# Reversing the order of the row tiles in three prompt attentions of a two-layer decoder step

## The chip, the cores and the metric

The kernel runs on one core of a Trainium2 chip. The metric is the device time of one execution in microseconds (us); below, the median of three runs. Engines are named as in the profile: PE (TensorE, with PEld for its weight loads), DVE (VectorE), ACT (ScalarE), POOL (GpSimd) and SP (the queue that issues most DMAs).

## What is computed

One inference step of two layers for a prompt of 1024 rows and eight samples of four rows. The change touches only the prompt's three attentions. NSA (layer 0) adds three branches per row: compressed blocks, all earlier keys ("sel"), and a window of 512 keys ("win"). Diff and DSA (layer 1) are causal over all earlier keys; DSA keeps 256 of them by a score. Cut to the parts that matter:

```python
s = jnp.einsum('btghd,bngd->btghn', qg, kc) * scale            # NSA, compressed (32 blocks)
mask_w = (dlt >= 0) & (dlt < NSA_WINDOW)                       # NSA, window of 512
o = g[..., 0:1] * o_c + g[..., 1:2] * o_s + g[..., 2:3] * o_w
...
mask = (k_pos[None, :] <= qp[:, None])                         # diff: two softmax maps
attn = p[..., 0, :] - lam * p[..., 1, :]
...
top_s, top_i = lax.top_k(score, n_sel)                         # DSA: 256 keys of all earlier ones
o = jnp.einsum('btghn,btngd->btghd', p.astype(kvs.dtype), kvs[:, :, :, 1])
```

## The kernel before

All three attentions are run by one function, `attend_pairs`. The caller gives it a list of jobs in the order in which they are to be done. The 1024 prompt rows form 8 row tiles of 128; tile i sees (i + 1) x 128 keys, so tile 0 is the shortest and tile 7 the longest. A job is one branch of one tile for some heads; a job over more than 512 keys is split into a part of 512 and a remainder, and these parts' sums are joined by a few small DVE operations on a "lift" (L1328 to L1353). Jobs are cut into **units** of about 1024 score columns in two halves: four heads at a time when the keys are 128, two when they are 256, one when they are 384 or 512. NSA has 77 units (8 of them "compressed", 32 keys wide), diff and DSA 38 each.

A unit goes through these steps: scores and mask on PE (L1259, L1267) into one of two PSUM pairs; the row maximum on DVE (L1313); exponentials on ACT, one instruction per head and half (L1394); scaling by the reciprocal sum on DVE (NSA and DSA L1419, or L1416 for units of at most 256 keys; diff L1578 and L1581, or L1575 and L1576); transposes on PE (L1282), whose results are copied to SBUF by ACT (L1239; in NSA every fourth copy is DVE's); and the values on PE (L1425, L1548, L1585), which add into a bank of the tile. When a tile's last unit has been added, DVE closes it (L1553, L1589, L1719).

The order is written out by hand, one loop per engine, software-pipelined over iterations t:

```python
for t in range(U + LAG + 1):          # PE; LAG = 7
    if t < U:
        scores(t)
    if 0 <= t - LAG < U:
        turn(t - LAG)
    if t - LAG - 1 >= 0:
        add(t - LAG - 1)
```

DVE does in iteration t the maximum of unit t, the reciprocals of a job that ended with unit t - 1, the scaling of unit t - 6, a close, and in DSA one step of `between`: the search for the 256 best keys of the sample rows (`top_mask`, L1757), 33 steps in all. ACT does the exponentials of unit t and the copies of unit t - 7. Scores of unit t wait for the exponentials of unit t - 2, because there are two PSUM pairs. The first 7 iterations have no transposes, the last 8 no scores. Each attention is a block of its own, with a barrier ahead and behind.

Sums of tile i stand in bank 6 or 7, by i % 2, and the first values of tile i wait for the close of tile i - 2.

Of the kernel before, what the change touches and what calls it, by code (L numbers as in the profile page):

```python
# [15 lines left out]
P = 128  # L16
D = 1024
KT = D // P
SEQ = 1024
# [1135 lines left out]
def attend_pairs(k, name, jobs, values, close, scale, maps=False, dve_copies=None, between=None):  # L1155
# [6 lines left out]

    nc = k.nc
    LAG, SLOTS, PIECES = 7, 9, 6
    units, last_of = [], []
    for d, jb in enumerate(jobs):
        for a, (k0, kn) in enumerate(parts_of(jb["n"])):
# [4 lines left out]
    U = len(units)  # L1172
# [13 lines left out]
    ends = {u: tiles[u] for u in range(U) if u == U - 1 or tiles[u + 1] != tiles[u]}  # L1186

    def copies_to(c, dve):
        return sum(1 for x in range(c) if on_dve(x) == dve)

    with ExitStack() as st:
# [15 lines left out]
        closed = k.sem(st, f"{name}_closed")  # L1207
# [15 lines left out]
        def scores_of(u):  # L1223

            un = units[u]
            v = k.pair[u % 2][:, :].rearrange("p (g m) -> p g m", g=2)[:, :, 0:len(un["xs"]) * un["kn"]]
            return v.rearrange("p g (x n) -> p g x n", n=un["kn"])
# [19 lines left out]
        with nc.Block() as block:  # L1247
            @block.tensor
            def _(pe):
                begun = set()  # L1250

                def scores(u):
                    un = units[u]
                    jb, n, nx = jobs[un["job"]], un["kn"], len(un["xs"])
                    if u >= 2:
                        pe.wait_ge(exped, u - 1)
                    for x, xj in enumerate(un["xs"]):
                        for g in range(2):
                            last = pe.matmul(k.pair[u % 2][:, g * 512 + x * n:g * 512 + (x + 1) * n], jb["q"](g, jb["js"][xj]),  # L1259
                                             jb["keys"](g, jb["js"][xj])[:, un["k0"]:un["k0"] + n], start=x == 0, stop=False, skip_group_check=True)  # L1260
                    for at, ap in jb["masks"]:
                        lo, hi = max(at, un["k0"]), min(at + ap.shape[1], un["k0"] + n)
                        if lo >= hi:
                            continue
                        for g in range(2):
                            m = ap[:, lo - at:hi - at]
                            last = pe.matmul(scores_of(u)[:, g, :, lo - un["k0"]:hi - un["k0"]], k.identb[:, :],  # L1267
                                             m.unsqueeze(1).to_broadcast([P, nx, hi - lo]), start=False, stop=True, skip_group_check=True)
                    last.then_inc(scored, 1)

                def turn(u):
                    pe.wait_ge(scaled, u + 1)
                    un = units[u]
                    for c in range(pieces_from[u], pieces_to[u]):
                        if c >= 2:
                            pe.wait_ge(copied[on_dve(c - 2)], copies_to(c - 1, on_dve(c - 2)))
                        for i, (g, x, y) in enumerate(pieces[c][1]):
                            if small(un):
                                col = g * P
                            else:  # L1280
                                col = (g * len(un["xs"]) + x) * un["kn"] + y * P
                            last = pe.transpose(k.bank[4 + c % 2][:, i * P:(i + 1) * P], p_sb[:, u % SLOTS, col:col + P], k.const("ident"))  # L1282
                        last.then_inc(turned, 1)

                def add(u):
                    un = units[u]
                    jb = jobs[un["job"]]
                    i = jb["tile"]
                    await_copies(pe, pieces_to[u])
                    if i >= 2:  # L1290
                        pe.wait_ge(closed, i - 1)
                    for c in range(pieces_from[u], pieces_to[u]):
                        for b, (g, x, y) in enumerate(pieces[c][1]):
                            last = values(pe, jb, k.bank[6 + i % 2], g, jb["js"][un["xs"][x]], un["k0"] // P + y,
                                          pT[:, c % PIECES, b * P:(b + 1) * P], (i, g) not in begun)
                            begun.add((i, g))
                    last.then_inc(summed, 1)

                for t in range(U + LAG + 1):
# [7 lines that stand above are left out]
            @block.vector  # L1307
            def _(dve):
# [46 lines left out]
                for t in range(U + LAG + 1):  # L1355
                    if t < U:
                        maximum(t)
                        if t in last_of:
                            differences(last_of.index(t))
                    if t - 1 in last_of:  # L1360
                        factors(last_of.index(t - 1))
                    if 0 <= t - LAG + 1 < U:
                        u = t - LAG + 1
                        scale(dve, slot_of(u), of_unit(rs, u)).then_inc(scaled, 1)
                    if 0 <= t - LAG < U:
                        for c in range(pieces_from[t - LAG], pieces_to[t - LAG]):
                            if on_dve(c):
                                copy_piece(dve, c)
                    if t - LAG - 2 in ends:
                        u = t - LAG - 2  # L1370
                        dve.wait_ge(summed, u + 1)
                        close(dve, ends[u], k.bank[6 + ends[u] % 2]).then_inc(closed, 1)
                    if between is not None:
                        next(between, None)
                dve.wait_ge(summed, U)
                close(dve, ends[U - 1], k.bank[6 + ends[U - 1] % 2]).then_inc(closed, 1)
                if between is not None:
                    for _ in between:
                        pass
# [82 lines left out]
def nsa_prompt(k):  # L1462
# [3 lines left out]
    with ExitStack() as st:  # L1466
# [58 lines left out]
                            dve.tensor_copy(vcd[a * NCP:(a + 1) * NCP, g, a * HD:(a + 1) * HD], k.bank[1][0:NCP, g * HD:(g + 1) * HD])  # L1525

        jobs = []
        for i in range(SEQ // P):
            i0 = max(0, i - WIN // P)
            own = (i - i0) * P  # L1530
            q = lambda g, j, i=i: k.qT[rows_of(g), j, i * P:(i + 1) * P]
            gates = k.gates[:, i, :].rearrange("p (g j k) -> p g j k", g=2, k=3)
            for branch, name, first, masks in (
                    (1, "sel", 0, [(i * P, k.mask("causal"))]),
                    (2, "win", i0, ([(0, k.mask("win_low"))] if i >= WIN // P else []) + [(own, k.mask("causal"))])):
                n = (i + 1 - first) * P
                for js in jobs_of(n):
                    jobs.append(dict(n=n, tile=i, js=js, branch=branch, first=first, name=name, masks=masks, q=q,
                                     gate=gates[:, :, js[0]:js[-1] + 1, branch],
                                     keys=lambda g, j, name=name, first=first, i=i: k.kT[name][rows_of(g), first * P:(i + 1) * P]))  # L1540
            jobs.append(dict(n=NCP, tile=i, js=range(4), branch=0, masks=[(0, k.mask("cmp_mask")[:, i * NCP:(i + 1) * NCP])], q=q,
                             gate=gates[:, :, :, 0], keys=lambda g, j: kc[rows_of(g), :]))
# [15 lines left out]
def diff_prompt(k):  # L1558

    nc = k.nc  # L1560
    with ExitStack() as st:
        out = k.sb(st, "diff_out", [P, SEQ // P, 512])
        jobs = []
        for i in range(SEQ // P):
            n = (i + 1) * P
            for js in jobs_of(n):
                jobs.append(dict(n=n, tile=i, js=js, masks=[(i * P, k.mask("causal"))],
                                 q=lambda m, h, i=i: k.qT[rows_of(m), h, i * P:(i + 1) * P],
                                 keys=lambda m, h, n=n: k.kT[f"dk{h // 2}"][rows_of(m), 0:n]))
# [131 lines left out]
def dsa_prompt(k):  # L1701

    with ExitStack() as st:
        starts = [index_start(i) for i in range(SEQ // P)]
        sel = k.sel
        jobs = []
        for i in range(SEQ // P):
            n = (i + 1) * P
            for js in jobs_of(n):
                jobs.append(dict(n=n, tile=i, js=js, masks=[(0, sel[:, starts[i]:starts[i] + n])],  # L1710
                                 q=lambda g, j, i=i: k.q2T[rows_of(g), j, i * P:(i + 1) * P],
                                 keys=lambda g, j, n=n: k.kT["dsa"][rows_of(g), 0:n]))

        def values(pe, jb, o, g, j, y, w, start):
            return add_values(pe, o, g, j, k.v["dsa"][:, y, :], w, start)

        def close(dve, i, o):
            z = k.mix[:, 4:8, i * P:(i + 1) * P]
            return dve.tensor_tensor(z, o[:, :].rearrange("p (j q) -> p j q", j=4), z, ALU.mult)  # L1719
# [998 lines left out]
```

## Time and profile before

| what | us |
|---|---|
| median of 3 runs (2242.57 to 2244.8) | 2243.43 |
| the profiled execution | 2245.1 |
| its span, first to last instruction | 2243.3 |
| PE busy / DVE busy / ACT busy | 1819.1 / 1207.8 / 647.8 |

The profile is one execution. Its span lies inside its time, the 1.8 us between them lie around it. Busy times of different engines overlap, so they don't add up to the span.

### The profile page before, as it was taken

The numbers are of one execution on the slowest core, as the hardware profiler recorded it, in microseconds if no ns is written. First come the engines' busy times: TensorE is split into PE (matmuls) and PEld (weight loads), VectorE is DVE, ScalarE is ACT, GpSimd is POOL, SyncE is SP. The second block draws the span as 40 slices with busy tenths as digits, with TensorE's granted clock in tenths as the row PEclk, the third lists the DMA queues.
The fourth block names the chain that finished last, engine by engine and source line by source line (L and its number), as shares of the span: only waits on it lengthen the run. The fifth ranks groups of instructions, "written<-read, shape, count | busy, mean of one in ns | idle before, by whom it ended". The sixth has DMA issues, their size and how long they took to land. (4 is left out here: it accounts for less than half of the span.)

```text
span 2243.3 us, 29201 instructions
## 1 busy us (share of the span) xinstructions
PE 1819.1 (81%) x11598; PEld 1271.3 (57%) x11609; DVE 1207.8 (54%) x2392; ACT 647.8 (29%) x1596; POOL 210.7 (9%) x202
## 2 busy tenths in 40 slices
PE   4799996769999666796999977978867666787698
PEld 2699994246666444574766644544543334544376
DVE  2421005547777662444123999945975999332355
ACT  3411213545666112103011000005643443322211
POOL 1232210000000431000011000000011000232000
PEclk9799997659999888798999999989978898898799
DMA  7311113500000664411111101000011000586331
GB/s 262 122 69 60 39 39 119 188 3 1 1 1 1 243 264 188 153 57 60 46 44 44 47 20 39 32 8 1 1 29 47 1 1 1 204 358 249 128 143 50
DMA packets 36164, 188.53 MB, mean 84 GB/s; under 512 B 5916, under 2 KB 6013, under 8 KB 19452
## 3 DMA queue, kind: packets, MB, share of 16 engines
q0 software_dynamic: 17296, 102.82, 11.8%
q1 hardware_dynamic: 18734, 83.84, 10.2%
q8 instruction: 93, 1.52, 0.3%
q14 instruction: 41, 0.34, 0.0%
HBM read 171.69 MB, written 19.12 MB: 85 GB/s over the span
## 5 line engine op out<-in xcount | busy, mean ns | idle before, releaser
L819 PE MATMUL banks<-hT,w_in 128*128 128x352 f32 x864 | 264.0, 465 | 39.9 <-DVE qdT L891 18.8
L819 PEld LDWEIGHTS banks<-hT,w_in 128*128 128x128 f32 x864 | 163.7, 192 | 138.3 <-DVE qdT L891 21.1
L2589 PE MATMUL banks<-w_out_parts,mix_parts 128*128 128x512 f32 (+1 forms) x864 | 203.1, 398 | 12.0 <-DVE w_out_parts L2603 8.8
L2589 PEld LDWEIGHTS banks<-w_out_parts,mix_parts 128*128 128x128 f32 (+1 forms) x864 | 158.4, 184 | 58.2 <-issue 11.2
L1394 ACT ACTIVATE nsa_p<-banks,nsa_negmax 128x512 f32<-128x512 f32 (+3 forms) x192 | 104.2, 555 | 94.5 <-DVE nsa_negmax L1313 94.5
L814 PE MATMUL banks<-hT_rest,w_in_high 128*128 128x352 f32 x384 | 124.5, 324 | 0.0
L814 PE MATMUL banks<-hT_high,w_in_rest 128*128 128x352 f32 x384 | 124.3, 324 | 0.0
L814 PE MATMUL banks<-hT_high,w_in_high 128*128 128x352 f32 x384 | 124.2, 324 | 0.0
L943 ACT ACTIVATE mix<-banks 128x352 f32<-128x352 f32 x48 | 22.0, 466 | 348.5 <-PE banks L819 228.5
L1313 DVE TENSOR_REDUCE nsa_negmax<-banks 128x2 f32<-128x1024 f32 (+4 forms) x77 | 84.7, 1100 | 70.4 <-PE banks L1267 60.2
L816 PE MATMUL banks<-w_in,hT 128*128 128x256 f32 (+3 forms) x576 | 117.7, 359 | 1.3 <-PEq L575 1.3
L816 PEld LDWEIGHTS banks<-w_in,hT 128*128 128x128 f32 (+1 forms) x576 | 94.7, 185 | 19.1 <-issue 5.3
L1757 DVE TENSOR_SCALAR_CACHE_REDUCE dsa_mask<-mix,prompt_top_bits 128x384 bf16<-128x384 f32 (+2 forms) x102 | 90.5, 942 | 0.6
L1282 PE MATMUL banks<-cf,nsa_p 128*128 128x128 f32 x544 | 76.8, 281 | 15.9 <-ACT nsa_pT L1239 13.2
L1282 PE MATMUL banks<-cf,dsa_p 128*128 128x128 f32 x288 | 42.0, 291 | 56.7 <-ACT dsa_pT L1239 55.8
L1394 ACT ACTIVATE dsa_p<-banks,dsa_negmax 128x512 f32<-128x512 f32 (+3 forms) x96 | 54.7, 580 | 114.1 <-DVE dsa_negmax L1313 114.1
L1922 PE MATMUL banks<-cf,l_ring 128*128 128x128 f32 x384 | 63.3, 305 | 22.1 <-DMA l_ring<-in_diff_k_cache,rows 8.2
L1757 DVE TENSOR_SCALAR_CACHE_REDUCE dsa_mask<-prompt_top_upper,prompt_top_bits 128x384 bf16<-128x384 bf16 (+2 forms) x90 | 80.3, 941 | 0.9 <-DVE kv_rows L874 0.3
L1282 PEld LDWEIGHTS banks<-cf,nsa_p 128*128 128x128 f32 x544 | 59.7, 144 | 36.1 <-issue 20.3
L891 DVE TENSOR_SCALAR qT<-banks 128x352 f32<-128x352 f32 x12 | 6.3, 525 | 133.1 <-PE banks L814 133.1
L809 PE MATMUL banks<-w_in_high,hT_high 128*128 128x264 f32 (+1 forms) x216 | 64.8, 300 | 16.1 <-DVE hT_rest L845 16.1
L1282 PEld LDWEIGHTS banks<-cf,dsa_p 128*128 128x128 f32 x288 | 33.2, 149 | 72.5 <-issue 44.3
(546 smaller groups left out, 3594.8 us busy)
## 6 DMA issues: line engine op xcount, KB each, us to landing
w_in<-in_w_in SPq DMA_DIRECT2D x24, 1056.0 KB, 4.9
ada_w<-in_ada SPq DMA_DIRECT2D x24, 1024.0 KB, 5.3
w_out<-in_l_w_out SPq DMA_DIRECT2D x8, 1024.0 KB, 5.0
x_in<-in_x_prompt SPq DMA_DIRECT2D x2, 2048.0 KB, 24.5
nsa_ring<-in_state_l_win_kv POOLq DMA_DIRECT2D x8, 512.0 KB, 5.9
x_after<-in_x_prompt SPq DMA_DIRECT2D x1, 4096.0 KB, 15.6
x_mid<-x_after SPq DMA_DIRECT2D x8, 512.0 KB
x_after<-x_mid SPq DMA_DIRECT2D x1, 4096.0 KB, 15.9
```

The lines of the kernel that those rows point to most:

```text
L809: last = pe.matmul(bank[0:rows, 0:n], lhs, rhs, start=a == 0 and x == 0, stop=a == KT - 1 and x == 2)
L814: last = pe.matmul(bank[:, 0:cn], lhs, rhs, start=a == 0 and x == 0, stop=a == KT - 1 and x == 2)
L816: last = pe.matmul(bank[0:rows, 0:n], k.hT[:, a, r0:r0 + rows], w[:, j % slots, a, 0:n], start=(a == 0), stop=(a == KT - 1))
L819: last = pe.matmul(bank[:, 0:cn], w[:, j % slots, a, m * P:(m + 1) * P], k.hT[:, a, c0:c0 + cn], start=(a == 0), stop=(a == KT - 1))
L891: last = dve.tensor_scalar(q[:, what + m, c0:c0 + cn], bank[:, 0:cn], SCALE, None, ALU.mult)
L943: act.activation(k.mix[:, what + m, c0:c0 + cn], k.bank[i % 4][:, 0:cn], ACT.Silu).then_inc(free[i % 4], 1)
L1282: last = pe.transpose(k.bank[4 + c % 2][:, i * P:(i + 1) * P], p_sb[:, u % SLOTS, col:col + P], k.const("ident"))
L1313: last = dve.tensor_reduce(of_unit(nm, u), scores_of(u), X, ALU.max, negate=True)
L1394: last = act.activation(slot_of(u)[:, g, x], scores_of(u)[:, g, x], ACT.Exp, bias=of_unit(nm, u)[:, g, x:x + 1], accum_out=of_unit(rs, u)[ ...
L1757: last = dve.tensor_scalar(m, v, threshold(j), None, op, ALU.add, accum_out=seen[:, j:j + 1])
L1922: last = pe.transpose(o[:, j * P:(j + 1) * P], ring.run[:, g % ring.slots, c % 2 * 4 + j, k_col[m]:k_col[m] + P], k.const("ident"))
L2589: last = pe.matmul(k.bank[u % 4][0:n, :], lhs, rhs, start=a == 0 and x == 0, stop=a == KT - 1 and x == 2)
```

## The change

The three loops that build the jobs run over the tiles from 7 down to 0. Within a tile nothing changes: NSA still has "sel", "win" and then the compressed job. Since bank and close order followed the tile's number, the helper now numbers the tiles by their turn in the list.

```diff
     nc = k.nc
     LAG, SLOTS, PIECES = 7, 9, 6
+
+    turn_of = {}
+    for jb in jobs:
+        turn_of.setdefault(jb["tile"], len(turn_of))
+    sum_bank = lambda i: k.bank[6 + turn_of[i] % 2]
...
-                    if i >= 2:
-                        pe.wait_ge(closed, i - 1)
+                    if turn_of[i] >= 2:
+                        pe.wait_ge(closed, turn_of[i] - 1)
                     for c in range(pieces_from[u], pieces_to[u]):
                         for b, (g, x, y) in enumerate(pieces[c][1]):
-                            last = values(pe, jb, k.bank[6 + i % 2], g, jb["js"][un["xs"][x]], un["k0"] // P + y,
+                            last = values(pe, jb, sum_bank(i), g, jb["js"][un["xs"][x]], un["k0"] // P + y,
...
-                        close(dve, ends[u], k.bank[6 + ends[u] % 2]).then_inc(closed, 1)
+                        close(dve, ends[u], sum_bank(ends[u])).then_inc(closed, 1)
...
-        for i in range(SEQ // P):
+        for i in reversed(range(SEQ // P)):
             i0 = max(0, i - WIN // P)
...
-        for i in range(SEQ // P):
+        for i in reversed(range(SEQ // P)):
             n = (i + 1) * P
```

The last pair of lines stands twice, in `diff_prompt` and `dsa_prompt`. The new lines move the later ones of the file down by 5, so L1259 of before is L1264 of the change.

Three places show what moves. The first is PE at the start of the NSA block: the scores (out into `banks0` and `banks1`, from keys and `qT`) and masks (`identb`) of the first units, before:

```order
L1259 MATMUL banks0<-sel_T,qT 128x128 x8
L1267 MATMUL banks0<-cb,identb 128x512 x2
L1259 MATMUL banks1<-win_T,qT 128x128 x8
L1267 MATMUL banks1<-cb,identb 128x512 x2
L1259 MATMUL banks0<-kc_T,qT 128x32 x8
L1267 MATMUL banks0<-cb,identb 128x128 x2
L1259 MATMUL banks1<-sel_T,qT 128x256 x4
```

and now the same place in the change, up to the first transposes (`nsa_p` into `banks2`):

```order
L1264 MATMUL banks0<-sel_T,qT 128x512 x2
L1272 MATMUL banks0<-cb,identb 128x128 x2
L1264 MATMUL banks1<-sel_T,qT 128x512 x2
L1272 MATMUL banks1<-cb,identb 128x128 x2
L1287 MATMUL banks2<-cf,nsa_p 128x128 x8
```

Units of 128, 32 and 256 keys have given way to units of 512 in the fill; before, the fill has two units of 128, one compressed and four of 256. The second place is ACT at the end of the NSA block, exponentials (L1394, L1388 for the compressed unit) and copies (`nsa_pT`), before:

```order
L1394 ACTIVATE nsa_p,nsa_sum<-banks0,nsa_negmax 128x512 x2
L1239 ACTIVATE nsa_pT<-banks2 128x512
L1394 ACTIVATE nsa_p,nsa_sum<-banks1,nsa_negmax 128x128 x8
L1405 ACTIVATE nsa_lift<-nsa_lift 128x16
L1239 ACTIVATE nsa_pT<-banks2 128x512 x2
L1388 ACTIVATE nsa_p<-nsa_p 128x256
L1239 ACTIVATE nsa_pT<-banks2 128x512 x10
```

and now:

```order
L1399 ACTIVATE nsa_p,nsa_sum<-banks0,nsa_negmax 128x256 x4
L1244 ACTIVATE nsa_pT<-banks2 128x512
L1244 ACTIVATE nsa_pT<-banks2 128x256
L1393 ACTIVATE nsa_p<-nsa_p 128x256
L1244 ACTIVATE nsa_pT<-banks2 128x256
L1399 ACTIVATE nsa_p,nsa_sum<-banks0,nsa_negmax 128x128 x8
L1244 ACTIVATE nsa_pT<-banks2 128x512
L1244 ACTIVATE nsa_pT<-banks2 128x256
L1399 ACTIVATE nsa_p,nsa_sum<-banks1,nsa_negmax 128x128 x8
L1393 ACTIVATE nsa_p<-nsa_p 128x256
L1244 ACTIVATE nsa_pT<-banks2 128x512 x6
```

The units of tile 1 (256) and tile 0 (two of 128, one compressed) now end the list, with the copies of older units between them. The third place is DVE at the end of the diff block, from the last maximum (`diff_negmax`) on, before:

```order
L1313 TENSOR_REDUCE diff_negmax<-banks1 128x2
L1328 TENSOR_TENSOR diff_least<-diff_negmax 128x4
L1329 TENSOR_TENSOR diff_lift<-diff_least,diff_negmax 128x8
L1578 TENSOR_SCALAR diff_p<-diff_p,diff_sum 128x512
L1581 SCALAR_TENSOR_TENSOR diff_p<-diff_p,diff_sum 128x512
L1341 TENSOR_TENSOR diff_sum<-diff_sum,diff_lift 128x8
L1342 TENSOR_TENSOR diff_least<-diff_sum 128x4
```

and now, from the last maximum on and then the last scalings and closes:

```order
L1318 TENSOR_REDUCE diff_negmax<-banks1 128x8
L1351 RECIPROCAL diff_sum<-diff_sum 128x8
L1354 TENSOR_SCALAR diff_sum<-diff_sum,lam 128x4
L1583 TENSOR_SCALAR diff_p<-diff_p,diff_sum 128x384
L1586 SCALAR_TENSOR_TENSOR diff_p<-diff_p,diff_sum 128x384
...
L1580 TENSOR_TENSOR diff_p<-diff_p,diff_sum 128x1024
L1581 TENSOR_TENSOR diff_p<-diff_p 128x512
L1594 COPY diff_out<-banks3 128x512 x3
```

The last unit is one of 128 keys for four heads, not split, and the last three scalings are the kind over both halves at once, where before there were five pairs of 512-wide ones.

## Rows read from the trace of the kernel before

**Rows 1.** The page's first part: busy time, share of the span, instructions of each engine.
```profile
PE 1819.1 (81%) x11598; PEld 1271.3 (57%) x11609; DVE 1207.8 (54%) x2392; ACT 647.8 (29%) x1596; POOL 210.7 (9%) x202
```
**Rows 2.** Stretches: start:end, length, busy PE, PEld, DVE, ACT, POOL (instructions), granted clock, DMA.
```profile
471.60:495.40 23.80, 19.30 (x112) 11.85 (x112) 11.05 (x18) 14.24 (x64) 0.00 (x0) 0.57 0.00 1
495.40:729.70 234.30, 220.25 (x2050) 147.44 (x2048) 172.14 (x334) 144.73 (x432) 0.00 (x0) 0.98 0.01 1
729.70:749.50 19.80, 17.16 (x202) 14.37 (x202) 11.41 (x27) 8.50 (x22) 0.00 (x0) 1.00 0.00 1
1527.10:1546.30 19.20, 12.68 (x68) 5.25 (x68) 10.20 (x14) 12.77 (x49) 0.00 (x0) 0.82 0.00 1
1546.30:1636.10 89.80, 78.93 (x499) 49.77 (x499) 82.15 (x142) 58.64 (x174) 0.00 (x0) 1.00 0.00 1
1636.10:1651.80 15.70, 12.60 (x102) 11.53 (x102) 11.88 (x24) 6.84 (x16) 0.00 (x0) 1.00 0.00 1
1712.80:1897.90 185.10, 117.25 (x835) 65.63 (x844) 176.43 (x321) 76.79 (x230) 0.00 (x0) 0.88 0.00 1
1897.90:1931.20 33.30, 27.89 (x288) 20.24 (x288) 17.86 (x41) 19.38 (x46) 0.00 (x0) 1.00 0.01 2
```
**Rows 3.** Waits from 474 to 750: who for whom, us, times, longest.
```profile
ACT nsa_p L1394 <- DVE nsa_negmax L1313: 94.5, 66, 4.1
...
PE banks L1282 <- ACT nsa_pT L1239: 13.2, 18, 1.8
```
**Rows 4.** Timeline, NSA's maxima: start, us, engine, line, operands, idle before and releaser.
```profile
678.14 1.23 DVE L1313 TENSOR_REDUCE nsa_negmax<-banks 128x8 f32<-128x1024 f32 x1 [1.30 <-PE banks L1267]
...
686.02 1.23 DVE L1313 TENSOR_REDUCE nsa_negmax<-banks 128x2 f32<-128x1024 f32 x1 [1.70 <-PE banks L1259]
...
712.77 1.23 DVE L1313 TENSOR_REDUCE nsa_negmax<-banks 128x2 f32<-128x1024 f32 x1 [0.65 <-PE banks L1267]
```
**Rows 5.** Groups by shape, ACT in NSA: count, busy us, mean ns, idle before.
```profile
L1394 ACT ACTIVATE nsa_p<-banks,nsa_negmax 128x512 f32<-128x512 f32 x88 | 59.8, 685 | 60.5 <-DVE nsa_negmax L1313 60.5
L1239 ACT ACTIVATE nsa_pT<-banks 128x512 f32<-128x512 f32 x98 | 55.6, 601 | 8.5 <-PE banks L1282 8.3
...
L1394 ACT ACTIVATE nsa_p<-banks,nsa_negmax 128x128 f32<-128x128 f32 x56 | 19.7, 377 | 9.8 <-DVE nsa_negmax L1313 9.8
...
L1394 ACT ACTIVATE nsa_p<-banks,nsa_negmax 128x256 f32<-128x256 f32 x24 | 11.1, 473 | 9.3 <-DVE nsa_negmax L1313 9.3
```
**Rows 6.** Timeline, NSA's first maximum and first transposes.
```profile
474.42 1.23 DVE L1313 TENSOR_REDUCE nsa_negmax<-banks 128x8 f32<-128x1024 f32 x1 [3.39 <-PE banks L1267]
...
495.45 1.92 PE L1282 MATMUL banks<-cf,nsa_p 128*128 128x128 f32 x8
```
**Rows 7.** Timeline, scores of a 512-wide unit, in NSA and in DSA's fill.
```profile
540.97 1.13 PE L1259 MATMUL banks<-win_T,qT 64*128 64x512 f32 x4
...
1747.65 2.08 PE L1259 MATMUL banks<-dsa_T,qdT 64*128 64x512 f32 x4
```
**Rows 8.** Timeline, diff on DVE: scaling a 128-wide unit, and a 512-wide one.
```profile
1550.84 1.22 DVE L1575 TENSOR_TENSOR diff_p<-diff_p,diff_sum 128x1024 f32<-128x1024 f32 x1
...
1552.71 1.23 DVE L1313 TENSOR_REDUCE diff_negmax<-banks 128x2 f32<-128x1024 f32 x1
...
1641.90 0.48 DVE L1578 TENSOR_SCALAR diff_p<-diff_p,diff_sum 128x512 f32<-128x512 f32 x1
...
1643.08 0.48 DVE L1578 TENSOR_SCALAR diff_p<-diff_p,diff_sum 128x512 f32<-128x512 f32 x1
```
**Rows 9.** Groups by shape, DVE in DSA, columns as in rows 5.
```profile
L1419 DVE TENSOR_SCALAR dsa_p<-dsa_p,dsa_sum 128x512 f32<-128x512 f32 x48 | 20.7, 481 | 0.2
...
L1416 DVE TENSOR_TENSOR dsa_p<-dsa_p,dsa_sum 128x1024 f32<-128x1024 f32 x6 | 7.3, 1217 | 0.0
...
L1719 DVE TENSOR_TENSOR mix<-banks,mix 128x512 f32<-128x512 f32 x8 | 5.5, 684 | 9.6 <-PE banks L1425 9.6
...
L1329 DVE TENSOR_TENSOR dsa_lift<-dsa_least,dsa_negmax 128x8 f32<-128x8 f32 x6 | 1.0, 167 | 0.2
```

More of the change, by code:

```diff
@@ L1375, in _ @@
                 dve.wait_ge(summed, U)
-                close(dve, ends[U - 1], k.bank[6 + ends[U - 1] % 2]).then_inc(closed, 1)
+                close(dve, ends[U - 1], sum_bank(ends[U - 1])).then_inc(closed, 1)
                 if between is not None:
@@ L1706, in dsa_prompt @@
         jobs = []
-        for i in range(SEQ // P):
+        for i in reversed(range(SEQ // P)):
             n = (i + 1) * P
```

## The prediction

> **What bounds the kernel now.** I read the page's first part first: TensorE (PE) is busy for four fifths of the span, VectorE (DVE) for half [rows 1]. That is an average, so I next cut the span into the three attention blocks with the view by stretches [rows 2]. The reader should take three things from it. The three blocks last 277.9 us (NSA, 471.6 to 749.5), 124.7 us (diff, 1527.1 to 1651.8) and 218.4 us (DSA, 1712.8 to 1931.2). Each begins and ends at a barrier, so nothing outside a block sees the order inside it, and the change of the time is the sum of three changes. And in each block I separate a fill (the first 7 units, only scores, maxima and exponentials run, since a unit is turned 7 iterations later), a steady part, and a drain of 8 iterations without scores.
>
> In NSA's steady part PE is busy 220.25 of 234.30 us, yet it is not simply PE's block. The waits there show a ring [rows 3]: ScalarE (ACT) waits for DVE's maximum in 66 places, and PE waits 13.2 us for ACT's copies of the turned weights. The ring is: scores, maximum, exponential, ACT's copies of an older unit, PE's transposes and values, and then the scores two units on. Eight units of the last tile take from 686.02 to 712.77 [rows 4], so 26.75/8 = 3.34 us a unit. In diff, DVE is busy 82.15 and PE 78.93 of 89.80 us; in DSA, DVE is busy 176.43 of the first 185.10 us, because the search of the sample rows is interleaved there. So ACT's and DVE's cost per unit decides, not PE's alone.
>
> **What the change does to each part.** A unit is about 1024 score columns whatever its tile, so PE's work per unit hardly differs. ACT's does: a 128-wide unit has 8 exponentials of 0.377 = 3.0 us, a 256-wide one 4 of 0.473 = 1.9 us, a 512-wide one 2 of 0.685 = 1.4 us [rows 5]. Before, the expensive units stand in the fill, where ACT has no copies. After, they stand at the end, and the cheap ones fill. No instruction is added or removed, no DMA moves; the waits on a closed tile follow the new numbering and stay two tiles behind.
>
> *NSA, fill.* Before, the first maximum starts at 474.42 and the first transposes at 495.45 [rows 6]: 21.0 us for 7 units. After, two score buffers alternate, so two units take one round of scores, maximum and exponential. The scores of a 512-wide unit took 1.13 us at the full granted clock and 2.08 us at 1.2 GHz [rows 7], the maximum 1.23, the exponential 1.4, and I allow 0.4 for the hand-overs, an estimate: 4.2 or 5.1 us a round, 2.1 or 2.6 a unit, 14.7 or 18.2 us for 7. That is -6.3 to -2.8 us. The fill of before had a mean granted clock of 0.57 [rows 2], so I go near the slow end: **-4**.
>
> *NSA, end of the scores.* The last eight units become four of 256, two of 128 and two compressed ones, with ACT's copies now due among them. A unit of 128 followed by the compressed one, already met in mid-block by tile 6, took from 678.14 to 686.02 = 7.9 us [rows 4], where two ordinary ones take 6.7: +1.2 each. Two of them are +2.4. Each 256-wide unit has 0.5 us more ACT work in the ring; half of it shown would be 4 x 0.25 = +1.0. Together +3.4, of which I take **+3**. Bounds: 0 (all hidden) and +7, where each 128 costs 2.5 and each 256 0.5. NSA in sum: **-1**, from -6 to +4.
>
> *Diff, fill.* Before it is 19.2 us with the first scores, some 17.4 for 7 units; the clock there is 0.82 [rows 2], between the two rounds above: 16.4, **-1** (bounds 14.7 and 18.2, so -2.7 to +0.8).
>
> *Diff, steady part and drain.* Scaling a wide-row unit is two DVE operations from 1550.84 to 1552.71, 1.87 us; a 512-wide pair takes from 1641.90 to 1643.08, 1.18 us [rows 8]. Two of the three costly scalings leave the steady part (-1.4); two 256-wide exponentials enter it (+1.0). All three costly scalings enter the drain: +2.1. There DVE also waits for the last unit's sums before it may scale on, and these come after 3.0 us of exponentials, not 1.4: +1.6. Three 384-wide scalings are some 0.2 us shorter each than 512-wide ones, -0.6, and the split tile's six small operations after the last exponential go, -0.5. Drain **+2.6**, steady part **-0.4**. The drain of before, 15.7 us, would become some 18. Diff in sum: **+1** (from -2 to +4).
>
> *DSA.* Here the fill saves nothing: DVE is at work in 95% of the first 185.1 us, and every iteration up to the 33rd carries one step of the search. So the sum is over DVE's own work in those iterations, by rows [rows 9]. Wide scalings (1.22) go from 6 to 3, pairs of 384 from 6 to 4, pairs of 512 (0.96) from 15 to 20; with 0.8 for a 384 pair, an estimate between half and all of the 512's, that is -0.5. Two maxima more are 1024 wide (1.23), not 768 (three quarters of it and a little, an estimate): +0.5. Three tiles are closed in that time rather than six: -2.0. Seven split jobs end there rather than five, each with six operations of about 0.17: +2.0; three short ones fewer, each one small operation and its wait of 0.2 together, an estimate, -0.6. Together -0.6. After that PE and ACT set the pace: two 256-wide units +1.0, the last 128-wide exponentials +1.6, and four units of six transposes and twelve values instead of eight and sixteen, -1.5. DSA in sum: **+0.5** (from -3 to +4).
>
> The sum is -1 + 1 + 0.5 = **+0.5 us**. The profiled execution took 2245.1 us (span 2243.3 and 1.8 around it), so it would read 2245.6; the median of the runs is 1.7 us lower, 2243.43, and I put the same step on it and round up to **2244.3**, since the unknowns in the tails are larger upward than downward.
>
> The Trainium skill bears on the first term, in "ScalarE: Activation LUTs", in its section on the ACTIVATE rate: an ACTIVATE with a pointer bias is a fixed part of about 280 ns and 0.83 ns for each column. By it the 128-wide unit would be 8 x 387 = 3.1 us and the 512-wide one 2 x 707 = 1.4, an estimate; the rows of this trace give 3.0 and 1.4, so the sum would stay.
>
> **The rivals.** *The tail on ACT loses more than the fills give (slower).* Place: the last eight units of NSA, and the last three of the other two. For it: two 128-wide units in a row make ACT's load 3.0 us and two copies of 0.6 [rows 5] per iteration, 4.2, above the 3.34 us pitch. Against it: single such units already stand among the long tiles of before, and cost only the +1.2. With the upper bounds of the tails, +7 in NSA, +4 in diff, +3 in DSA and a fill that gives -4, the time is +10: about 2253. It decides once the three tails cost 3.7 us more than in my sum. Chance 0.19.
>
> *The fills are worth more (faster).* If the clock is full through NSA's fill it gives -6.3, diff's -2.7, and if the ordinary units hide the exponentials of the 256-wide ones, the tails fall to +3: -6, about 2237.5. For it: every fourth copy in NSA is DVE's, so ACT is not in every round at its limit. Against it: 0.57 of clock before. Chance 0.12.
>
> *The clock stays low longer (slower).* In the fill of before PE was busy 19.30 of 23.80 us; in the new one it idles about a fifth of each slow round and half of each fast one. In diff the trace shows the clock falling in the fill and back at 1.00 for the steady part [rows 2]. If it stayed at 1.2 GHz for some 6 us into the steady part of NSA and diff, PE work of about 3 us in each would double: +6, about 2249.5. Beside it stands "TensorE: Matmul & The Clock Gate", section "HAM oscillation — how this bites in real kernels", in the Trainium skill: a PE that idles between bursts is throttled again and pays the slow clock each time; the fill of diff, at 0.82, agrees. Chance 0.05.
>
> *The change doesn't do what it says* is out: the listing shows the units reversed on each engine, with the same operations.
>
> **How the numbers follow.** 0.2% is 4.5 us, about what a measurement of this kernel tells from no change. The forecast, within that of 2243.43, has 0.64; slower 0.19 + 0.05 = 0.24; faster 0.12. The forecast's own range is 2240 to 2248; to leave out no more than 2 in 10 I go to 2239 and 2251, which takes in most of the slower tail and little of the faster case.
>
> **What would show it.** NSA's first transposes some 4 us earlier after its start, and maxima of the last eight units more than 3.34 us apart; diff's fill 1 us shorter and its drain 2 to 3 us longer; DSA's first 33 iterations as long as before within 2 us; the rest of the span alike. I am wrong if a fill gains over 6 us, if a tail loses over 6, or if a stretch outside the three blocks moves.

## The result, and the profile after

The changed kernel took 2256.87 us (median of 20 runs, 2245.67 to 2265.68) against 2245.45 for the kernel before on the same chip (20 runs, 2240.19 to 2252.19): ratio 1.0049, 95% interval 1.0034 to 1.0063. So it is slower by 11.4 us, where the forecast had it slower by 0.9, and it lies outside the forecast's range of 2239 to 2251. The profiled execution took 2250.84 us, which is near the fast end of its runs; what it shows is therefore less than the whole loss.

The page's first part after, the line that answers to [rows 1]:

```profile
PE 1831.4 (81%) x11600; PEld 1281.6 (57%) x11609; DVE 1211.4 (54%) x2392; ACT 646.4 (29%) x1596; POOL 215.9 (10%) x202
```

PE is busy 12 us longer for the same work. The stretches after, cut as in [rows 2] at the first scores, the first transposes, the last maximum and the end of each block (columns as there; for DSA the cut within the block stands behind the 33rd iteration):

```profile
471.00:489.50 18.50, 14.93 (x41) 4.21 (x41) 10.57 (x17) 10.91 (x29) 0.00 (x0) 0.66 0.00 1
489.50:731.40 241.90, 221.91 (x2128) 153.59 (x2129) 174.23 (x344) 149.26 (x474) 0.00 (x0) 0.97 0.01 1
731.40:751.70 20.30, 19.53 (x196) 16.43 (x194) 12.31 (x20) 6.12 (x12) 0.00 (x0) 0.88 0.00 1
1533.60:1550.40 16.80, 11.59 (x40) 3.35 (x41) 10.84 (x16) 11.40 (x30) 0.00 (x0) 0.84 0.00 1
1550.40:1640.00 89.60, 80.73 (x540) 53.53 (x540) 79.72 (x140) 59.23 (x184) 0.00 (x0) 0.99 0.00 1
1640.00:1657.40 17.40, 13.02 (x93) 11.60 (x90) 14.12 (x23) 7.62 (x27) 0.00 (x0) 0.90 0.00 1
1719.00:1903.70 184.70, 124.26 (x827) 69.81 (x836) 175.74 (x330) 75.41 (x212) 0.00 (x0) 0.86 0.00 1
1903.70:1940.00 36.30, 30.22 (x300) 23.29 (x296) 18.74 (x32) 20.76 (x64) 0.00 (x0) 0.91 0.01 1
```

The reader is to see three things. NSA's fill is 5.3 us shorter (18.50 against 23.80), and its steady part is 7.6 us longer (241.90 against 234.30). Diff is as long as before within 1 us, DSA 2.6 us longer, all of it after the 33rd iteration. And the three drains (for DSA the part behind the 33rd iteration), which had a granted clock of 1.00 before, now have 0.88 to 0.91.

Between NSA's end and diff's start the profile has 4.3 us more than before, and behind DSA 3.0 us less, for instructions that the change does not touch. I don't read these as effects: the stretch from NSA's last transposes to diff's first maximum, the same instructions in each, took 783.0 us in the profile of one run below (e7) and 795.3 in another (e12). Single profiles therefore speak here only for the places within a block, and the medians for the time.

NSA after, the waits that answer to [rows 3] (who for whom: us, times, longest):

```profile
ACT nsa_p L1399 <- DVE nsa_negmax L1318: 93.1, 65, 4.2
PE banks L1287 <- ACT nsa_pT L1244: 18.2, 23, 1.8
```

ScalarE's (ACT's) wait for the maxima is the same. TensorE's (PE's) wait for ACT's copies of the turned weights grew from 13.2 us in 18 places to 18.2 in 23. One such place, the window job's 128-key unit of tile 4, in the timeline of the changed kernel:

```profile
639.62 1.23 DVE L1318 TENSOR_REDUCE nsa_negmax<-banks 128x8 f32<-128x1024 f32 x1 [0.32 <-PE banks L1272]
...
640.88 0.37 ACT L1399 ACTIVATE nsa_p<-banks,nsa_negmax 128x128 f32<-128x128 f32 x1 [1.60 <-DVE nsa_negmax L1318]
...
643.29 0.40 ACT L1399 ACTIVATE nsa_p<-banks,nsa_negmax 128x128 f32<-128x128 f32 x1
...
643.74 1.12 ACT L1244 ACTIVATE nsa_pT<-banks 128x512 f32<-128x512 f32 x2
...
644.52 1.94 PE L1287 MATMUL banks<-cf,nsa_p 128*128 128x128 f32 x8 [1.81 <-ACT nsa_pT L1244]
...
647.93 1.13 PE L1264 MATMUL banks<-sel_T,qT 64*128 64x512 f32 x4
...
649.31 1.23 DVE L1318 TENSOR_REDUCE nsa_negmax<-banks 128x2 f32<-128x1024 f32 x1 [2.43 <-PE banks L1272]
```

ACT has eight exponentials from 640.88 to 643.7. Both copies that are due in this iteration stand behind them, at 643.74. PE's next transposes need the bank that the first copy empties, so PE waits 1.81 us. And then those transposes take 1.94 us, where the same eight took 1.04 to 1.09 elsewhere: here the granted clock had fallen by the end of the wait. (At other places it fell a little later: at tile 6 the six transposes behind the wait took their usual 0.85 us, and the next six 1.22.) From the 128-key unit's maximum to the second maximum after it is 9.69 us; two ordinary units take 6.7 [rows 4].

I look at five such places in the changed kernel, each from a 128-key unit's maximum to the second maximum after it. At tiles 7, 6, 5 and 4 the window job's 128-key unit is followed by the compressed one; at tile 0, at the end, the selected job's 128-key unit is followed by the window's, and then comes the compressed one. Columns as in the stretches above; the third number from the end is the granted clock:

```profile
506.57:516.02 9.45, 7.68 (x71) 5.89 (x70) 5.58 (x16) 5.14 (x22) 0.00 (x0) 0.82 0.01 2
555.82:564.94 9.12, 7.31 (x69) 4.78 (x68) 5.32 (x16) 4.68 (x21) 0.00 (x0) 0.85 0.01 2
599.53:607.63 8.10, 6.29 (x71) 4.66 (x70) 5.93 (x15) 4.88 (x21) 0.00 (x0) 1.00 0.02 4
639.62:649.31 9.69, 7.88 (x74) 6.10 (x73) 5.93 (x15) 4.88 (x21) 0.00 (x0) 0.82 0.01 2
723.29:731.40 8.11, 6.37 (x70) 5.04 (x69) 5.42 (x11) 6.46 (x34) 0.00 (x0) 0.88 0.01 2
```

and in the kernel before, where only three lie within the steady part (tiles 4, 5, 6; tile 7's falls into the drain):

```profile
586.27:594.36 8.09, 6.31 (x71) 4.68 (x70) 5.93 (x15) 4.88 (x21) 0.00 (x0) 1.00 0.00 0
628.95:638.13 9.18, 8.18 (x71) 5.77 (x72) 5.93 (x15) 5.18 (x22) 0.00 (x0) 0.81 0.00 0
678.14:686.02 7.88, 6.30 (x69) 4.70 (x70) 5.32 (x16) 5.04 (x22) 0.00 (x0) 1.00 0.01 2
```

The clock fell at one place of three before and at four of five after. PE's wait, read from its matmuls in the timeline, was 1.78, 1.00 and 1.56 us before, and is 1.74 to 1.81 at all five after. Why it differs stands in the numbering of the copies: every fourth piece is VectorE's (DVE's), counted along the units. Counted from the kernel's own rule, the pair of copies due at tile 5's place was numbers 75 and 76 before, and 75 is DVE's, which has no exponentials to do first; it is 60 and 61 after, both ACT's. In the timeline of before, DVE's copy and then PE's wait for ACT's:

```profile
631.30 0.68 DVE L1239 COPY nsa_pT<-banks 128x512 f32<-128x512 f32 x1
...
633.08 0.63 ACT L1239 ACTIVATE nsa_pT<-banks 128x512 f32<-128x512 f32 x1
...
633.76 0.85 PE L1282 MATMUL banks<-cf,nsa_p 128*128 128x128 f32 x4 [1.00 <-ACT nsa_pT L1239]
```

There is a sixth place, the 128-key unit of tile 4's selected job, with no compressed unit beside it but units of 512. Before, three of the four places ahead of the drain (this one included) had a DVE copy in their pair; after, of the six only tile 7's has, as second of the pair. So the new order moved copies from one engine to the other just where ACT is fullest. I took this for the cause, and the experiments test it.

The sixth place shows that the length of the wait is not all. PE waits there for ACT's copy nearly as long as at tile 4's window job, 1.77 us against 1.81. But its last scores before the wait were 4 matmuls of 512 columns, where the compressed unit's are 16 of 32:

```profile
623.05 1.13 PE L1264 MATMUL banks<-win_T,qT 64*128 64x512 f32 x4
...
626.16 1.07 PE L1287 MATMUL banks<-cf,nsa_p 128*128 128x128 f32 x8 [1.77 <-ACT nsa_pT L1244]
...
641.41 1.08 PE L1264 MATMUL banks<-kc_T,qT 64*128 64x32 f32 x16
```

The transposes behind the wait take 1.07 us, and the clock of the place is 1.00 (8.31 us; 7.80 before, with a wait of 1.00). The same holds in the profiles of e1 and e4 below: 8.30 us at 1.00, with a wait of 1.76. No experiment takes the kind of scores by itself, so that they make the difference is not shown.

### The profile page after: what moved, and what is told of

Read it like the earlier page. It is cut to its first block and busy times, and to the rows that moved or that the text cites. A ratio compares the mean times of both kernels' runs of the same rounds, so it can differ in the third digit from the quotient of the medians.

```text
span 2249.1 us, 29173 instructions
## 1 busy us (share of the span) xinstructions
PE 1831.4 (81%) x11600; PEld 1281.6 (57%) x11609; DVE 1211.4 (54%) x2392; ACT 646.4 (29%) x1596; POOL 215.9 (10%) x202
## 5 line engine op out<-in xcount | busy, mean ns | idle before, releaser
L1287 PE MATMUL banks<-cf,nsa_p 128*128 128x128 f32 x544 | 77.6, 284 | 19.7 <-ACT nsa_pT L1244 18.2
L1318 DVE TENSOR_REDUCE diff_negmax<-banks 128x2 f32<-128x1024 f32 (+3 forms) x38 | 44.2, 1166 | 54.7 <-PE banks L1264 43.5
## 6 DMA issues: line engine op xcount, KB each, us to landing
x_after<-x_mid SPq DMA_DIRECT2D x1, 4096.0 KB, 15.7
```

The lines of the kernel that those rows point to most:

```text
L1318: last = dve.tensor_reduce(of_unit(nm, u), scores_of(u), X, ALU.max, negate=True)
```

## The experiments

Each run was timed in five rounds beside the kernel before; ratios are to that kernel's runs on the same chip, with 95% intervals, and its medians there were 2245.40 (e1 to e4), 2243.84 (e5 to e8), 2243.85 (e9 to e12) and 2244.01 us (e13, e14).

### Which block (e1 to e4)

Of the three lines of the change, one alone is reversed in e1 (NSA), e2 (diff) and e3 (DSA); e4 is the whole change again.

```
-        for i in range(SEQ // P):
+        for i in reversed(range(SEQ // P)):
```

> Only the NSA block takes its tiles from the longest down; diff and DSA keep their order. In the profiled execution of the change the NSA block ended 2.2 us later than before, although its fill was 6 us shorter. Theory A (each block pays at its own tail): the time is +2 to +4 us against the kernel before. Theory B (the slow part is the granted clock, which falls in PE's waits at the units of 128 keys, more or less often from one execution to the next): +4 to +8 us with a wider spread of the runs than the kernel before has. Rival C (the extra time is in DSA): 0 to +2 us, spread as before.

> Only the diff block is reversed. In the profiled execution of the change that block took 122.6 us against 122.9. Theory A and rival C: -1 to +1 us. Theory B: 0 to +2 us, since the block has only two units of 128 keys and its PE waits are short.

> Only the DSA block is reversed. In the profiled execution of the change its first 33 iterations took as long as before and its tail 3.1 us more. Theory A: +2 to +4 us. Theory B: +2 to +5 us, with the tail at the low clock in some executions. Rival C: +6 to +10 us, with most of the change's spread.

> The change as it is, beside the three single reversals on the same chip. Theories A and B: its difference is the sum of the three within 3 us, +8 to +13 us. If the three sum to clearly less, the blocks act on one another over the barriers, through the state of the clock in which a block leaves PE.

Measured: NSA alone 2253.78 us, 1.0043 (1.0022 to 1.0063). Diff alone 2242.39, 0.9988 (0.9970 to 1.0007). DSA alone 2247.04, 1.0007 (0.9989 to 1.0025). All three 2257.03, 1.0052 (1.0035 to 1.0070). So NSA is the cause, by +8.4 us, more than theory A gave it and just above theory B; rival C, that the extra is DSA's, falls. Diff (-3.0) and DSA (+1.6) came out under both theories' numbers, and their intervals include no change. The wider spread of the runs that theory B announced for e1 did not show: its 12 runs lie within 16.9 us, the 35 of the kernel before within 16.4. The parts add up to +7.0 and the whole is +11.6, further apart than the 3 us that I had allowed; the intervals permit it, and e13 returns to it.

The profile of e1 (span 2247.8) shows what a single run can add. Tiles 7 and 5 at the same places:

```profile
506.25:517.05 10.80, 9.03 (x71) 6.33 (x70) 5.58 (x15) 5.15 (x22) 0.00 (x0) 0.70 0.01 2
...
600.88:610.55 9.67, 7.86 (x71) 5.91 (x70) 5.93 (x15) 4.88 (x21) 0.00 (x0) 0.82 0.01 3
```

Tile 5's place took 8.10 us at a clock of 1.00 in the changed kernel's profile and 9.67 at 0.82 here, with the same instructions and the same wait of 1.81 us. With the two levels 1.2 and 2.4 GHz, a mean of 0.82 means (1 - 0.82) x 2 x 9.67 = 3.5 us at 1.2 GHz, and these cost 1.57 us. At tile 7's place it lasted 6.5 us, and cost 10.80 - 9.45 = 1.35 more than the single fall. The profiles of e1 and e4 have a fall at all five places, that of the change at four.

### Which engine copies (e5, e8), and copies between exponentials (e6, e7)

e5 (NSA reversed) and e8 (old order) shift which of four copies is DVE's; no operation is added or taken away:

```
-    on_dve = lambda c: dve_copies is not None and c % dve_copies == dve_copies - 1
+    on_dve = lambda c: dve_copies is not None and c % dve_copies == 1
```

e6 (NSA reversed) and e7 (old order) let ACT make its copies of a 128-key iteration in NSA after the fourth exponential (`act_copies` holds the loop over ACT's copies that stood behind the exponentials; I call this interleaved below):

```
+                        if midway is not None and x == len(un["xs"]) // 2:
+                            midway()
...
+                    early = weave and LAG <= t < U and units[t]["kn"] == P
                     if t < U:
-                        exponential(t)
+                        exponential(t, (lambda u=t - LAG: act_copies(u)) if early else None)
...
-                    if 0 <= t - LAG < U:
+                    if 0 <= t - LAG < U and not early:
```

> Only NSA reversed, and of every four copies of turned weights VectorE takes the second instead of the fourth; nothing else differs and no work is added. Gap theory (at each 128-key unit TensorE waits for a copy that stands behind ScalarE's eight exponentials, 1.74 to 1.81 us at all six places after the change, 1.0 to 1.78 at four before it, because the reversal moved which copies are VectorE's; the granted clock then falls there): with VectorE's copy first at three of the places (gap 1.0), second at two (1.56) and at none of tile 7, the six gaps add up to some 7.9 us instead of 10.7, NSA has 2 to 4 low stretches fewer, and the time is 2247 to 2252 us. Rival (the loss is the small tiles at the end of the scores, whose exponentials meet the copies of long ones): same as with NSA alone reversed, 2252 to 2256.

> Only NSA reversed, and in a 128-key unit ScalarE makes its copies between the fourth and the fifth exponential instead of behind the eighth. Gap theory: TensorE's gaps at the six places fall under 0.7 us, the granted clock stays at its upper level in tiles 7 to 4, and the time falls by 7 to 12 us against NSA alone reversed, to 2242 to 2247. Rival (small tiles at the end): at most 2 us less, 2251 to 2256.

> All three attentions in the order of before, with ScalarE's copies in NSA's 128-key units between the fourth and the fifth exponential. Gap theory: four gaps of 1.0 to 1.78 us go and one or two low stretches with them, 3 to 7 us less than before, 2238 to 2243. Rival: 0 to 2 us less, 2243 to 2246.

> All three attentions in the order of before, but of every four copies in NSA VectorE takes the second instead of the fourth, so that at three of its 128-key units both copies stand behind ScalarE's exponentials. Gap theory: the four gaps before the drain add up to some 6.9 us instead of 5.3, one to three more low stretches come, and the time is 2247 to 2251 without any change of order. Rival: no change, 2244 to 2247.

Measured: e5 2246.09 us, 1.0003 (0.9988 to 1.0018); e6 2235.68, 0.9971 (0.9957 to 0.9986); e7 2239.38, 0.9978 (0.9964 to 0.9991); e8 2248.33, 1.0028 (1.0010 to 1.0047). All four went the gap theory's way, e7 and e8 within its numbers, e5 and e6 below them: shifting one number takes the loss of the reversed NSA away, and the same shift makes the old order slower without any change of order. The shift moves copies in all of NSA, though; e6 touches only the iterations of 128-key units. In the profiles NSA, from its first maximum to its last transposes, took 278.2 us in e1 and 265.4 in e6. Of these 12.8 us the six places give 11.1, and 9.0 of them lie at the four in mid-block beside a compressed unit, so the rival "small tiles at the end" is not where the gain comes from.

In e6, at tile 4's place, ACT's copies now stand at 635.48, between the fourth exponential and the fifth, and PE's wait is 0.31 us:

```profile
635.14 0.37 ACT L1401 ACTIVATE nsa_p<-banks,nsa_negmax 128x128 f32<-128x128 f32 x1
635.48 1.10 ACT L1244 ACTIVATE nsa_pT<-banks 128x512 f32<-128x512 f32 x2
...
636.23 1.06 PE L1287 MATMUL banks<-cf,nsa_p 128*128 128x128 f32 x8 [0.31 <-ACT nsa_pT L1244]
...
636.43 0.40 ACT L1401 ACTIVATE nsa_p<-banks,nsa_negmax 128x128 f32<-128x128 f32 x1
```

Two of e6's five places, tiles 7 and 4 (the other three, and the sixth, are at a clock of 1.00 too):

```profile
504.91:511.63 6.72, 6.27 (x70) 4.57 (x68) 5.49 (x16) 4.92 (x22) 0.00 (x0) 1.00 0.00 0
...
632.83:640.99 8.16, 6.46 (x72) 4.65 (x70) 5.85 (x15) 4.78 (x21) 0.00 (x0) 1.00 0.01 2
```

Tile 4's place is no shorter than 8.1 us, because PE then waits 1.62 us for a copy of DVE, behind the scores of a 512-wide unit, and the clock stays at 1.00 in this wait too:

```profile
641.21 0.52 PE L1287 MATMUL banks<-cf,nsa_p 128*128 128x128 f32 x3 [1.62 <-DVE nsa_pT L1244]
```

The places of e8, the old order (tiles 4, 5, 6), with waits of 1.77 to 1.80 us:

```profile
586.34:594.43 8.09, 6.32 (x71) 4.69 (x70) 5.92 (x14) 5.03 (x22) 0.00 (x0) 1.00 0.00 0
629.32:638.98 9.66, 7.86 (x71) 5.75 (x70) 5.92 (x14) 4.88 (x21) 0.00 (x0) 0.82 0.00 0
677.65:687.09 9.44, 7.64 (x69) 5.69 (x68) 5.14 (x15) 4.88 (x21) 0.00 (x0) 0.82 0.01 2
```

Tile 6's place cost 7.88 us before and 9.44 here. What the length of the wait alone does not tell is whether the clock falls. In e5 these were two of the places, tiles 6 and 4, with waits of 1.02 and 1.00 us:

```profile
554.15:561.53 7.38, 6.33 (x69) 4.63 (x70) 5.32 (x16) 4.93 (x22) 0.00 (x0) 1.00 0.01 2
...
637.69:647.12 9.43, 8.38 (x74) 5.77 (x73) 5.93 (x14) 5.00 (x22) 0.00 (x0) 0.82 0.01 2
```

The clock fell at the second and not at the first. In e8 it stayed at tile 4's place, with a wait of 1.77 us. So why it falls at one wait and not at another stays open. Over e5's five places it fell at three (tiles 7, 5 and 4), two fewer than in e1.

### The wait or the clock (e12)

e12 is NSA reversed with its copies left where they were. In a 128-key iteration PE makes its transposes twice, into the same place, so that it has more to do before the gap:

```
+                            for _ in range(2 if name == "nsa" and u + LAG < U and units[u + LAG]["kn"] == P else 1):
-                            last = pe.transpose(k.bank[4 + c % 2][:, i * P:(i + 1) * P], p_sb[:, u % SLOTS, col:col + P], k.const("ident"))
+                                last = pe.transpose(k.bank[4 + c % 2][:, i * P:(i + 1) * P], p_sb[:, u % SLOTS, col:col + P], k.const("ident"))
```

> Only NSA reversed, copies as there, but the transposes that TensorE makes in a 128-key unit are made twice, so that it has 1.1 us more to do before each of the six gaps; the copy that it waits for comes no earlier. If the fall of the granted clock is what the gaps cost: gaps of some 0.7 us, three or more low stretches of 3.4 us fewer, and 3 to 6 us less than NSA alone reversed, in spite of some 50 transposes more: ratio 1.001 to 1.003. If the wait itself is the cost and the clock only goes with it: no gain, ratio 1.004 to 1.007.

Measured: 2247.09 us, 1.0000 (0.9983 to 1.0017), against 1.0043 for e1. With more work for PE, the kernel is some 9.6 us faster by the two ratios (give or take 6, by their intervals). Three of the five places, tiles 7, 5 and 4:

```profile
507.32:515.41 8.09, 7.19 (x79) 5.57 (x78) 5.49 (x15) 5.16 (x22) 0.00 (x0) 1.00 0.01 2
...
597.67:605.76 8.09, 7.16 (x79) 5.52 (x78) 5.83 (x14) 4.88 (x21) 0.00 (x0) 1.00 0.01 4
637.74:646.04 8.30, 7.36 (x82) 5.74 (x81) 5.83 (x14) 4.89 (x21) 0.00 (x0) 1.00 0.01 2
```

The three places still take 8.1 to 8.3 us (tile 6's 7.88, tile 0's 7.49) where e6 came down to 6.72 at best, since the copy comes no earlier, but none of the five has a fall of the clock; PE's wait there is 0.9 to 1.1 us. NSA took 269.9 us in this profile, 8.3 less than in e1, and the six places give 7.8 of that. So some 9.6 of the 16 us that lie between e1 and e6 go with the clock. That the wait itself is the smaller part is likely, but the intervals are too wide to show it. My expectation of 1.001 to 1.003 was too careful.

### All three blocks, and the version that beats both (e9, e10, e11, e13, e14)

e9 is the whole change and e10 the old order, both with the copies interleaved in all three blocks; e11 is e9 with DSA in its old order. e13 and e14 are e9 and e11 with the interleaving in NSA alone. The edits are those above.

> The whole change, and in all three attentions ScalarE makes its copies of a 128-key unit between the exponentials. Gap theory: NSA falls as it did with NSA alone reversed (16 us in the ratios), and the rest of the change costs what it cost before, so 2 to 8 us under the kernel before: ratio 0.9965 to 0.999. Rival (each tail costs of itself, and the three costs add up): above the kernel before still, ratio 1.0 or more.

> The order of before in all three attentions, with the same interleaving in all three. The other two attentions have one 128-key unit each beside copies (tile 4's, and none at their start), so at most 1 us beyond what NSA's interleaving gave: ratio 0.997 to 0.9985. Against the run with the whole change it tells what the order alone is worth where nothing stands behind the eight exponentials: by the sum of my prediction some 0, by the profiles of NSA so far 2 to 4 us in favour of the longest first.

> NSA and differential attention reversed, DSA in the order of before, all three interleaved. If the parts add up: NSA reversed and interleaved gave 0.9971, differential attention reversed 0.9988, so 0.995 to 0.997, the fastest of all; if the order of DSA is worth nothing either way, the same as the whole change interleaved.

> The whole change, with ScalarE's copies between the exponentials in NSA's 128-key units alone. If NSA's gaps are the whole cause: 16 us less than the whole change, as with NSA alone, ratio 0.996 to 0.9985. If the other blocks' order costs some 4 us of its own (the difference between the sum of the parts and the whole): 0.999 to 1.001.

> NSA and differential attention reversed, DSA in the order of before, only NSA interleaved. If the parts add up (0.9971 and 0.9988): ratio 0.995 to 0.9965, the fastest, and 1 to 3 us under the whole change interleaved in NSA. If the interleaving in the other two blocks costs the 4 us that the original order seemed to show, it is that much under the run with all three interleaved (0.9969); if that was scatter, equal to it.

Measured: e9 2239.77 us, 0.9978 (0.9961 to 0.9994); e10 2244.07, 0.9999 (0.9986 to 1.0011); e11 2237.82, 0.9969 (0.9955 to 0.9983); e13 2238.44, 0.9973 (0.9954 to 0.9993); e14 2235.12, 0.9964 (0.9946 to 0.9983). e13 settles the main question: the whole change, with nothing altered but the place of NSA's copies, goes from 1.0049 to 0.9973, 17 us. The same edit gives the old order only 4.5 us (e7, 0.9978). With the copies interleaved the two orders are thus alike, and no loss from the order is left. So the loss was NSA's gaps, and the 4.6 us between the sum of the parts and the whole need no cause in the other blocks. e10 missed its expectation by 1.4 thousandths. Its diff block, from the first maximum to the end, took 124.9 us in the profile and 123.7 in e7's, which is 1.2 of the 4.7 us between the two medians. NSA, from the first maximum to the last transposes (268.3 and 268.0), and DSA, from the first maximum to the last close (215.8 in both), took the same, so the profiles show no more of it in the three blocks; the intervals of the two runs overlap. Against e13 and e14, e9 and e11 were no faster, so interleaving in the other two blocks is at least no gain. e14, NSA and diff reversed with NSA interleaved, is the fastest of all by its ratio, 8.9 us under the kernel before; the intervals of e6, e9, e11 and e13 overlap its own, so what the orders of diff and DSA are worth there is not told apart from nothing.

## Why the prediction was wrong, step by step

- *NSA, fill, -4.* Right. First maximum and first transposes of the changed kernel:

```profile
473.16 1.23 DVE L1318 TENSOR_REDUCE nsa_negmax<-banks 128x2 f32<-128x1024 f32 x1 [2.42 <-PE banks L1264]
...
489.46 1.09 PE L1287 MATMUL banks<-cf,nsa_p 128*128 128x128 f32 x8
```

  16.3 us instead of 21.0, -4.7.
- *NSA, end of the scores, +3.* Right for the units that it counted. From the first maximum of tile 1 to the last of tile 0:

```profile
705.96 1.23 DVE L1318 TENSOR_REDUCE nsa_negmax<-banks 128x4 f32<-128x1024 f32 x1 [0.28 <-PE banks L1272]
...
731.40 0.42 DVE L1318 TENSOR_REDUCE nsa_negmax<-banks 128x8 f32<-128x256 f32 x1 [1.88 <-PE banks L1272]
```

  25.4 us for seven steps, where 7 x 3.34 would be 23.4: +2.0 (tile 0's fall of the clock included), so for NSA the rival "the tail on ACT loses more than the fills give" is not what happened.
- **The step that failed** is the one beneath it: "a unit of 128 followed by the compressed one, already met in mid-block by tile 6 ... +1.2 each. Two of them are +2.4." I priced only the two new places at the end, and took the places that already stood in mid-block as unchanged ("single such units already stand among the long tiles of before, and cost only the +1.2"). They were not. Nor did they all cost +1.2: I had read the price at tile 6 alone, and in the same trace tile 5's place took 9.18 us, +2.5, at a clock of 0.81. The four in mid-block, tile 7's now among them, took 9.45 + 9.12 + 8.10 + 9.69 = 36.4 us in the change's profile and 39.7 in e1's. Before, three took 25.2; with a fourth pair of ordinary units, 6.7, that is 31.9. So +4.5 in one execution and +7.8 in another, against nothing in my sum. Together with the fill, the tail, the drain (+0.5 in the change's profile) and the sixth place (8.3 - 7.8 = +0.5) this gives +2.8 and some +6, where NSA from its first maximum to its last transposes came out 3.5 and 6.8 longer (275.0 and 278.2 us against 271.5 and 271.4, e1 against e3's unchanged NSA). The price per place at a full clock, 8.1 - 6.7 = 1.4, was near my 1.2; what I left out is that the waits, and with them the falls of the clock, change with the numbering of the copies.
- I had the needed observation in the text, as an argument for another rival: "every fourth copy in NSA is DVE's". I never asked which copies these are after the reversal.
- *"The clock stays low longer"*, the rival that I gave 0.05, has the right resource at the wrong place: the fill's clock was better than before (0.66 against 0.57), and the clock fell anew in mid-block. The Trainium skill, in "TensorE: Matmul & The Clock Gate", section "A second HAM failure mode: psum-queue depth-cycling", tells of a kernel in which short idle times of TensorE between groups of matmuls, frequent enough, sent the clock back and forth, at a price each time. The traces here agree: waits of 1.0 to 1.8 us, and up to 1.6 us for a fall.
- *Diff, +1.* Fill 15.7 us against 17.4 from the first maximum to the first transposes (-1.8, said: -1); steady part -0.2 (said: -0.4); drain 17.4 against 15.7 [rows 2], +1.7 (said: +2.6). In the runs e2 is 0.9988, which does not differ from no change.
- *DSA, +0.5.* The first 33 iterations were 184.7 us against 185.1 (-0.4, said: -0.6). The tail was 36.3 against 33.3, +3.0 instead of +1.1, at a clock of 0.91 where it had been 1.00. In the runs e3 gives 1.0007, no difference.
- *The signs announced*: the fill, the last maxima, diff's fill and DSA's iterations came as said; diff's drain was 1.7 us longer, where I said 2 to 3. The stretches outside the blocks did move in the profile, but as they do from one execution to another.

## What to carry to other kernels

A reordering changes more than the order: whatever is dealt out by a running count (every fourth copy to the other engine, alternating banks) lands on other units. Before trusting a price read at one place, count where such a rule falls at every place that it will stand, before and after. A price read at one place may also be the lucky one: read every place of the kind that the trace has. And where TensorE waits 1 to 2 us, look at the granted clock after the wait, not just at the wait: here moving copies forward by four exponentials won back more than the change had cost, and giving TensorE useless work before the gap about what NSA's reversal had cost.

## What the hardware showed that I had not expected

- Beside a compressed unit, a wait of TensorE of 1.74 to 1.81 us went with a fall of the granted clock to 1.2 GHz at 14 of 15 places in three profiles (the whole change, e1 and e4), for 1.8 to 6.5 us each within the place. At the sixth place, with 512-wide units around it, a wait of 1.76 to 1.77 us went with none in the same three. In the old order (before, e2, e3 and e8) waits of 1.77 to 1.80 us beside a compressed unit went with a fall at 3 of 6 places. With the wait for the copy at 0.3 us (e6), or with more work before it (e12), it fell at none of the six in either.
- The same place with the same wait fell in one execution and not in another (tile 5: 8.10 us at 1.00, 9.67 at 0.82). That this widens the spread of the runs is not shown: the changed kernel's 20 runs lay within 20 us beside 12 for the kernel before, but e4, the same kernel again, lay within 13 beside 16.
- Some 50 superfluous transposes made a kernel 0.43% faster (1.0043 to 1.0000).
